# Conditioning multiply-adds placed otherwise, and half an output product and the first strips moved, in a two-layer decoder trunk

## What was changed

The multiply-adds ahead of unit 0 become 9 in place of 15, each unit has 2, 3, 3 in place of 3, 3, 2, and a last place with six of them, with the sum and the store of the last piece, stands behind the residual add of tile 1. Tile 0's first output product is split: its first four blocks come ahead of the turns of unit 5's probabilities, the other four behind. The two parts of `w_out` have a semaphore each, and the second is loaded four slices sooner. The weights of experts 0 and 1 are loaded ahead of the last six slices of `w_ada` instead of behind them. The first strips stand ahead of the last tile's first turn on TensorE, and their row copy ahead of that tile's eviction on ScalarE.

```diff
--- before.py
+++ after.py
@@ -258,7 +258,7 @@
         first_in = [sem(f"first_in{q}{half}") for q in range(PAIRS - 1) for half in "ab"]
         first_read, first_row, first_col = sem("first_read"), sem("first_row"), sem("first_col")
         win_in = {part: sem(f"win_in_{part}") for part in (0, 1, 2, 3, "c", "x", "b")}
-        wout_in = sem("wout_in")
+        wout_in = [sem(f"wout_in{part}") for part in "ab"]
         wpool_in = sem("wpool_in")
         gu_in = [sem(f"gu_in{j}") for j in range(NSLOT)]
         dn_in = [sem(f"dn_in{j}") for j in range(NSLOT)]
@@ -340,7 +340,9 @@
 
 
         LAG = 2
-        PLACES = [5, 15] + [3, 3, 2] * 6 + [3, 2, 2, 2, 2, 1] + [0] * 3
+        PLACES = [5, 9] + [2, 3, 3] * 6 + [2, 2, 3, 2, 2, 1] + [0] * 3 + [6]
+        BESIDE_MIX = len(PLACES) - 1
+        BEHIND_EXPERTS = sum(PLACES[:BESIDE_MIX])
         assert sum(PLACES) == NPC * KD
 
         def place_macs(i):
@@ -358,7 +360,7 @@
         def unit_places(u, q, what):
             return what(2 + 3 * u + q)
         LOADS = {0: ("c", C0), KD: ("x", X0), KD + 4: ("b", B0)}
-        WO_AT = [5 * KD, 8 * KD]
+        WO_AT = [5 * KD, 8 * KD - 4]
 
         def mod_waits(eng, n):
 
@@ -479,16 +481,17 @@
                 if n == WO_AT[0]:
 
                     sp.wait_ge(proj_ready, 6)
-                    sp.dma_start(wo[:, 0:WO_EARLY], wo_src[:, 0:WO_EARLY]).then_inc(wout_in, 16)
+                    sp.dma_start(wo[:, 0:WO_EARLY], wo_src[:, 0:WO_EARLY]).then_inc(wout_in[0], 16)
                 if n == WO_AT[1]:
 
                     sp.wait_ge(proj_ready, 16)
-                    sp.dma_start(wo[:, WO_EARLY:], wo_src[:, WO_EARLY:]).then_inc(wout_in, 16)
+                    sp.dma_start(wo[:, WO_EARLY:], wo_src[:, WO_EARLY:]).then_inc(wout_in[1], 16)
+                if n == BEHIND_EXPERTS:
+
+                    sp.wait_ge(proj_ready, len(PROJ))
+                    load_expert(0, 0, 0)
+                    load_expert(0, 1, 1, parts="ud")
                 load_ada(n)
-
-            sp.wait_ge(proj_ready, len(PROJ))
-            load_expert(0, 0, 0)
-            load_expert(0, 1, 1, parts="ud")
 
             sp.wait_ge(mac_step, NPC * KD)
             sp.dma_start(wpool, w_pool[0].rearrange("g (c p) n -> p (g c) n", p=P)).then_inc(wpool_in, 16)
@@ -765,8 +768,9 @@
                 norm(0, t)
                 if t:
                     raw_half(t - 1)
+            first_rows(0)
             raw_half(T - 1)
-            for q in range(PAIRS):
+            for q in range(1, PAIRS):
                 first_rows(q)
 
             def empty(m):
@@ -905,6 +909,8 @@
                         norm(1, t)
                     turned_half(0, 0)
                     norm(1, 2)
+                    for n in place_totals(BESIDE_MIX):
+                        ada_out(n)
                     for t in range(1, T):
                         turned_half(0, t)
                     rows_out(0, 0)
@@ -1150,6 +1156,8 @@
                 mix_in(1, a)
             scales(1)
             router(0)
+            for n in place_macs(BESIDE_MIX):
+                ada_mul(n)
             norm(1, 0)
             norm(1, 1)
             mix_in(2, 0)
@@ -1681,9 +1689,10 @@
             keep_clock(1, ps5[:, :])
             pe.wait_ge(vrow_in, 64)
             pe.transpose(ps4[:, 32:32 + V_ROWS], vrow[0:V_ROWS, :], ident[0:V_ROWS, 0:V_ROWS])
-            for t in range(T):
+            for t in range(T - 1):
                 first_turn(t)
             first_strips(0)
+            first_turn(T - 1)
             first_cols(0)
             for k in range(0, KD, 2):
                 first_product(k, range(6))
@@ -1754,9 +1763,10 @@
 
                 ps = mix_ps[t]
                 if t == 0 and a == 0:
-                    pe.wait_ge(wout_in, 32)
-                    pe.wait_ge(proj_dve, len(PROJ) - act_before[-1])
-                if a == 0:
+                    pe.wait_ge(wout_in[qs[0] // 4], 16)
+                    m = len(PROJ) - 2 + qs[0] // 4
+                    pe.wait_ge(proj_dve, m + 1 - act_before[m + 1])
+                if a == 0 and qs[0] == 0:
                     pe.wait_ge(att_ready, t + 1)
                     if t in (1, 3):
                         pe.wait_ge(h_ready, (t + 1) // 2)
@@ -1775,13 +1785,17 @@
             for u in range(ATT_U + 1):
                 if u < ATT_U:
                     scores(u)
+                if u == ATT_U - 2:
+                    mix_half(0, 0, range(0, 4))
                 if u:
                     turn_prob(u - 1)
                 for n in unit_places(u, 0, place_totals):
                     ada_total(n)
                 for m in BESIDE[u][0]:
                     project(m)
-                if u >= ATT_U - 2:
+                if u == ATT_U - 2:
+                    mix_half(0, 0, range(4, 8))
+                elif u > ATT_U - 2:
                     mix_half(u - ATT_U + 2, 0)
                 if u:
                     attend(u - 1)
@@ -1994,6 +2008,8 @@
                     turn_half(0, 0, 0)
                     turn_half(0, 0, 1)
                     mix_half(3, 0)
+                    for n in place_totals(BESIDE_MIX):
+                        ada_total(n)
                     turn_half(0, 1, 0)
                     turn_half(0, 1, 1)
                     logits(0, 0)
```

## The computation

```python
cond = jax.nn.silu(c)
h = x
for layer in range(DEPTH):
    mod = cond @ w_ada[layer] + b_ada[layer]            # 1024 -> 6 * 1024
    sh1, sc1, g1, sh2, sc2, g2 = jnp.split(mod, 6)
    u = rms_norm(h, norm_mix[layer]) * (1 + sc1) + sh1
    if layer % 2 == 0:
        proj = u @ w_in[j]                              # 1024 -> 2304
        q, k, v, bg, cg, xv = jnp.split(proj, SPLITS, axis=-1)
        attn = sliding_window_attention(q, k, v, sinks[j])   # 8 heads, window 128
        conv = short_conv_mixer(bg, cg, xv, conv_w[j])       # bg * conv3(cg * xv)
        mix = jnp.concatenate([attn, conv], axis=-1) @ w_out[j]
    else:
        mix = multiscale_pool_mixer(u, w_pool[j], pool_scale[j])
    h = h + g1 * mix
    u = rms_norm(h, norm_ffn[layer]) * (1 + sc2) + sh2
    h = h + g2 * grouped_moe(u, ...)                    # 16 experts, top 2
return rms_norm(h, norm_final)
```

## The kernel as it stood

| what | us |
|---|---|
| median of three runs | 685.75 (684.99 to 685.80) |
| span of the profiled execution | 686.3 |
| TensorE busy | 638.0 (93%) |
| VectorE busy | 353.9 (52%) |
| ScalarE busy | 171.6 (25%) |
| L956, VectorE's multiply-adds, recorded 70 times | 89.8, of which one 1.28; idle before them 9.3, 7.5 for a DMA |
| L1708, input projections, 192 passes | 88.1 |
| L1767, output products, 96 passes | 44.4 |
| 0 to 24: TensorE, VectorE busy; granted clock | 13.19, 9.57; 0.95 |
| 90 to 120 | 27.52, 26.27; 0.89 |
| 150 to 180 | 30.00, 29.14; 1.00 |
| 180 to 200 | 17.25, 19.54; 0.83 |
| 200 to 220 | 20.00, 16.97; 1.00 |
| 220 to 240 | 20.00, 5.28; 1.00 |

### Profiler output for the unedited kernel

How to read it: one execution, slowest core, us unless ns; L and a number is a source line. 1 busy time by engine, 2 the same in 40 slices (tenths; PEclk the granted TensorE clock), 3 DMA queues, 4 the chain that set the end, 5 groups by cost and what they waited for, 6 DMA issues and landing times. The chain is left out here.

```text
span 686.3 us, 8416 instructions
## 1 busy us (share of the span) xinstructions
PE 638.0 (93%) x2897; PEld 328.7 (48%) x2897; DVE 353.9 (52%) x714; ACT 171.6 (25%) x437; POOL 97.0 (14%) x85
## 2 busy tenths in 40 slices
PE   4899989999899996899999999989788999999994
PEld 3455434444444453445455554458345455555441
DVE  4116698799997336863433222264786233223325
ACT  5000322333323322212122211242421122122223
POOL 0020001000000014112223311100120313322210
PEclk9999998999899999999999999999889999999999
DMA  9999989887989416699999999386679999999836
GB/s 325 360 359 366 382 325 292 310 297 249 327 301 400 171 62 222 242 408 326 320 345 366 344 294 309 82 284 267 246 264 403 315 309 354 365 368 330 280 63 243
DMA packets 68568, 203.76 MB, mean 297 GB/s; under 512 B 9633, under 2 KB 18965, under 8 KB 68524
## 3 DMA queue, kind: packets, MB, share of 16 engines
q1 hardware_dynamic: 58836, 183.63, 73.1%
q0 software_dynamic: 9040, 18.87, 11.4%
q10 hardware_dynamic: 648, 0.71, 0.3%
HBM read 189.90 MB, written 23.11 MB: 310 GB/s over the span
## 5 line engine op out<-in xcount | busy, mean ns | idle before, releaser
L1884 PE MATMUL ps<-ring,work 128*128 128x512 f32 x288 | 128.2, 597 | 0.0
L956 DVE SCALAR_TENSOR_TENSOR acc<-adaw,cond,acc 128x1024 f32<-128x1024 f32 x70 | 89.8, 1284 | 9.3 <-DMA adaw<-in_w_ada_dram 7.5
L1708 PE MATMUL psY<-xu,ring 128*128 128x512 f32 x192 | 88.1, 613 | 0.0
L1884 PEld LDWEIGHTS ps<-ring,work 128*128 128x128 f32 x288 | 54.5, 191 | 67.4 <-issue 67.4
L1409 DVE TENSOR_TENSOR work<-work,ps 128x256 f32<-128x256 f32 (+1 forms) x32 | 11.9, 371 | 128.6 <-ACT work L861 98.7
L861 ACT ACTIVATE work<-ps 128x256 f32<-128x256 f32 (+1 forms) x32 | 11.0, 344 | 236.1 <-PE ps L1884 174.1
L1922 PE MATMUL psY<-ring,work 128*128 128x512 f32 x144 | 68.7, 622 | 0.0
L1708 PEld LDWEIGHTS psY<-xu,ring 128*128 128x128 f32 x192 | 36.4, 195 | 45.5 <-issue 45.3
L620 POOL DMA_INDIRECT h_dram<-work x20 | 33.2, 1661 | 153.7 <-DMA h_dram<-work 79.4
L854 ACT ACTIVATE work<-psA,modc,scl 128x128 f32<-128x128 f32 (+1 forms) x120 | 42.5, 434 | 41.0 <-PE psA L1861 41.0
L1439 DVE SCALAR_TENSOR_TENSOR work<-psY,work,gbc 128x512 f32<-128x512 f32 x40 | 28.2, 746 | 43.0 <-PE psY L1922 43.0
(11 more groups left out here) (267 smaller groups left out, 753.2 us busy)
## 6 DMA issues: line engine op xcount, KB each, us to landing
adaw<-in_w_ada_dram SPq DMA_DIRECT2D x84, 512.0 KB, 5.3
ring<-in_w_gate_dram SPq DMA_DIRECT2D x48, 512.0 KB, 7.8
ring<-in_w_up_dram SPq DMA_DIRECT2D x48, 512.0 KB, 12.7
ring<-in_w_down_dram SPq DMA_DIRECT2D x48, 512.0 KB, 10.4
xu<-in_w_gate_dram SPq DMA_DIRECT2D x16, 512.0 KB, 9.2
xu<-in_w_up_dram SPq DMA_DIRECT2D x16, 512.0 KB, 14.1
xu<-in_w_down_dram SPq DMA_DIRECT2D x16, 512.0 KB, 13.8
work<-in_w_ada_dram SPq DMA_DIRECT2D x12, 512.0 KB, 9.9
```

Of the source, the lines that this page charges most:

```text
L956: dve.scalar_tensor_tensor(total, adaw[:, n % ABUF, :], cond[:, k:k + 1], total if k else brow[:, :], ALU.mult, ALU.add).then_inc(mac_step, 1)
L1708: ins = pe.matmul(bank, wt, uT[:, k, :], start=(k == 0), stop=(k == KD - 1))
L1884: ins = pe.matmul(gu_ps[j % 2][:, :].rearrange("p (a f) -> p a f", a=2), xgT[:, j % 2, k, :], w_gu(j % 4)[:, :, k, :], start=(k == 0), sto ...
```

## Measured

Faster: a run takes 0.59% less time than it did.

The changed kernel takes 679.08 us (median of 15 runs, 676.28 to 682.72); the kernel before, beside it, 683.02 us (15 runs, 680.11 to 685.80). The ratio is 0.9941 with a 95% interval of 0.9922 to 0.9961, so the change saves 4.0 us, between 2.7 and 5.3. The 685.75 us known before the prediction was the median of only three of those runs. The two profiled executions differ by more, 686.3 against 680.4 us of span, since single executions of either kernel spread over about 6 us and neither of the two is a usual one. A timed run of the changed kernel stands 1.7 to 1.8 us above its span. By that the profiled execution of the kernel before would be a run of about 688.0 us, slower than all 15 timed ones, and that of the changed kernel (682.18 us) is its third slowest of 15.

A forecast was written before the change was run, and what follows sets the result against it. The prediction took TensorE, nearly always busy, as the bound, then VectorE at tile 0's residual add: 12 to 13 us from two waits and the start, less 5 to 6, leaves about 7, so 679 us, range 675 to 683.

The forecast's parts named there:

- VectorE becomes the limit at tile 0's residual add: Before tile 1's output product: TensorE waits some 3 us for VectorE's add and pays 2 to 3 us for the clock.
- the first wait: Near unit 0, at 100.63: TensorE's 2.12 us wait for VectorE goes, with the slow passes behind it about 5 us.
- the second wait: At unit 5's turns, 186.06: half an output product (3.6 us) fills the 2.75 us wait; about 5.5 us with the clock.
- strips and their wait leave the chain to the first product: At the start: the strips and their 0.72 us wait for the row copy no longer delay the first product, about 2 us.
- the six late multiply-adds and the earlier expert loads: Late multiply-adds (7.7 us) fall in VectorE's long waits for TensorE; everything behind the router shifts along unchanged.
- the named way to a slower kernel: Conditioning loads behind the expert loads land late; norms, transposes and router slip more than is gained: 688 us, slower 0.04.

## Looking back

### Why the prediction was right, and where it was not

The forecast was 679 us in a range of 675 to 683, a gain of about 7 us over 685.75. The time came out at 679.08 us, but the kernel before, over 15 runs, stands at 683.02, so the gain is 4.0 us (2.7 to 5.3). That the time itself met the forecast is luck: the starting time was 2.7 us too high and the gain 3 us too large.

The main cause of the gain is that six multiply-adds no longer stand in VectorE's way ahead of the attention, so two waits of TensorE go and it comes 12 us sooner to the turns ahead of the output product of tile 1. The new places with the sooner load of the output weights gave 0.9974, and 0.9926 with the strips besides, where the split and the strips alone gave 1.0006 and 1.0015. The main cause of its smallness is that VectorE then finishes tile 0's residual add too late and the product waits for it. The direction and this limit were forecast rightly, the size was too large, and two of the steps were wrong. In the pair of profiled executions the sum comes out nearly as forecast, 6.4 us behind that product and 5.5 us behind the router. But the steps were priced from an execution of the kernel before that was slower than all 15 timed runs, and where the rest of the difference to 4.0 us goes is open.

**Right: VectorE becomes the limit at tile 0's residual add.** The step said that TensorE would come to the output product of tile 1 at about 196.5, find the add ending near 200, wait some 3 us and pay the clock again. In the changed kernel the turns ahead of it start at 194.69 and TensorE is ready at 195.78, the add runs from 196.48 to 199.22 (0.5 us sooner than forecast), TensorE waits 3.59 us, and the product takes 9.66 in place of 7.13 us. TensorE was 12.0 us sooner at the turns and 8.9 us sooner behind the wait, and the slower product leaves 6.4. This limit is shown: with the add moved ahead of three multiply-adds, and all else as in the changed kernel, the wait vanished, the product took 7.03 us, and the ratio to the kernel before went from 0.9941 to 0.9879 (0.9835 to 0.9924, four runs).

**Right: the first wait goes with six multiply-adds less ahead of the attention.** The 2.12 us wait for VectorE near 100 and the slow projection behind it (9.65 us for 16 passes) are gone; TensorE is busy for all 30 us between 90 and 120. It is the new places that do it: with them and the sooner load of the output weights alone, this stretch is as full and the filler products right behind the last router product start 6.9 us sooner than before, while the split alone and the strips alone kept the wait near 100.

**Wrong: the split fills the second wait.** The step gave the 2.75 us wait ahead of the turns of unit 5, and the clock behind it, to the half product placed there. The split alone left the time at 1.0006 (0.9973 to 1.0040): it filled that wait, and 3.58 us of waiting stood before tile 1's product instead. Without the split, the rest of the change waited only 0.23 us at the turns and stood at 0.9917 (0.9889 to 0.9945). It is the earlier softmax of VectorE that removes this wait; the split adds nothing that can be measured.

**Wrong in its mechanism: strips and their wait leave the chain to the first product, about 2 us.** The last turn now stands behind the strips, at 18.78 in place of 16.18, so the strips (1.92 us) stay in the chain. What leaves it are two waits, 0.72 us for the row copy and 0.61 us of the last turn for its normalised tile. Counted from the first turn, the first product starts 1.7 us sooner with the strips moved alone (10.11 against 11.83), so the size was near. In the changed kernel it is only 0.93 us (21.78 - 10.88), because there the third turn took 1.89 us where 1.09 is full rate. This start then had no effect by itself: with the strips moved alone the ratio was 1.0015 (0.9992 to 1.0038), and VectorE, with its 15 multiply-adds and their loads, began the softmax of unit 0 at 90.35 against 90.15 before. Beside the new places and the sooner load the strips probably do pay, 0.9926 against 0.9972 with the earlier expert loads in their stead; the medians of these two differ by 1.5 us only, and why is not settled.

**Left out: the second load of the output weights.** The forecast did not speak of the one number that moves it four slices forward. The load stands in the same line of issues as the slices of `w_ada`, and each of those waits for a multiply-add. The new places without this number made the kernel slower, 688.74 us and 1.0092 (1.0054 to 1.0129), with a 9.77 us wait for that load; with it, 0.9974 (0.9954 to 0.9995). The Trainium skill, "DMA: Bandwidth & Descriptors", section "Anatomy of one DMA — SWDGE (gpsimd) path", says, in its account of loads issued by GpSimd, that DMA engines do not wait on semaphores: a wait is served by the issuing sequencer before it dispatches. These loads are issued by SyncE, and the trace agrees for them: eight slices are issued from 170.66 on over 13.37 us, and the load follows only then, at 184.08.

**Missed: a wait within unit 5.** The sum there needs the last multiply-add of its piece, and TensorE waits 2.08 us for it at 175.39. It should cost little in the changed kernel, because TensorE would only have come sooner to the 3.59 us wait; no run took it away. With the add moved ahead it is still there (2.08 us at 176.44), and nothing behind it covers it any more.

**Right: the six late multiply-adds and the earlier expert loads cost nothing that shows.** The multiply-adds run at 219.70, between VectorE's waits, and the last router products are 5.5 us sooner than before. The expert loads, added to the new places and the sooner load, changed the ratio from 0.9974 to 0.9972, with an interval of 0.0027 to either side. So the named way to a slower kernel, late slices behind the expert loads, did not come: even with a 7.31 us wait for those slices, in the run with the add moved, the router was 5.3 us sooner than in the changed kernel.

### What to carry to other kernels

When an engine's waits are filled by moving work, look for the next instruction that needs the slower engine, and place that engine's answer first: moving one add ahead of three multiply-adds was worth about as much again as the whole change. When work that frees buffers is moved later, list every load that is issued behind those buffers; one of them can cost more than the move brings. Parts of a change don't add up: the split and the strips brought nothing alone, the new places of the multiply-adds alone lost 0.9%, and a gain came only with the sooner load beside them. And price a change of half a per cent by the medians of many runs: one pair of traces showed 5.9 us where 15 runs of each kernel show 4.0.

### What the runs showed of the hardware

Waits of nearly one length left TensorE's clock in different states. The same 16 passes of tile 1's first output product followed a wait for tile 0's add in six kernels:

| kernel | wait, us | product, us | granted clock, 190 to 210 |
|---|---|---|---|
| whole change without the split | 3.29 | 7.10 | 1.00 |
| new places, sooner load, expert loads | 3.35 | 7.10 | 1.00 |
| new places, sooner load | 3.45 | 7.11 | 1.00 |
| new places, sooner load, strips | 3.46 | 8.80 | 0.91 |
| split alone | 3.58 | 9.72 | 0.85 |
| whole change | 3.59 | 9.66 | 0.83 |

7.1 us is the full rate, 2.4 GHz; where the granted clock is below 1.00 a part of the stretch ran at 1.2 GHz. TensorE had been busy without a pause for at least 15 us before each of these waits. The longer waits are the ones with the slow products, but 0.01 us separates 3.45 from 3.46, and in the kernel before shorter waits of 2.12 and 2.75 us were followed by products of 9.65 and 8.66 us. So the length of the wait does not decide alone. The Trainium skill, "TensorE: Matmul & The Clock Gate", section "What's actually happening", calls the number of products that run cold at the start of a kernel run-variable, since it depends on the phase of the clock gate's own running at that moment. The six products fit such a phase, but each comes from another kernel, so that two executions of one kernel differ by 2.5 us at one wait is not shown here.

The spread of the runs goes with the clock in part. Of the 15 runs of the changed kernel the two fastest (676.28 and 676.72 us) had a mean granted clock of 0.983 and 0.985, and the six slowest (681.27 us and more) 0.969 to 0.975; the seven between had 0.973 to 0.981, so the clock is not the whole of it.
